# Two meetings of the engines at every stage's end, or one

## The chip, the cores and the metric

The kernel runs on one core of one Trainium2 chip. Time is the device time of one execution, in microseconds (us). Before the change the median of three runs is 4006.82 us (4006.79 to 4007.18).

## The reference

The reference is two transformer-like blocks of two layers each, one after the other, on 512 tokens of width 1024, in float32.

The first block puts 16 meta tokens ahead of the tokens. Its first layer mixes a differential attention (4 heads, relative bias) and a grouped attention with rotary positions (8 heads); its second layer is a windowed attention with learned sinks (16 heads, window 128). Each layer ends in a squared-ReLU MLP of width 4096.

```
for i in range(DEPTH):
    h = h + mixer_i(_rmsnorm(h, norm_attn[i]))
    h = h + _sq_relu_mlp(_rmsnorm(h, norm_mlp[i]), w_up[i], w_down[i])
return _rmsnorm(h, norm_final)[:, N_META:]
```

Each layer of the second block projects the input to the operands of an mLSTM (4 heads) and of a gated delta rule (8 heads), runs both over the sequence in chunks, gates and adds their outputs, and closes with a gated feed-forward part between two layer norms.

```
y = sigmoid(gate_a) * (ha @ w_branch_a) + sigmoid(gate_b) * (hb @ w_branch_b)
x = _layernorm(DEEPNORM_ALPHA * x + y @ w_out, ln1_g, ln1_b)
x = _layernorm(DEEPNORM_ALPHA * x + (silu(gt) * up) @ w_ffn_down, ln2_g, ln2_b)
```

## The kernel before, in words

The program is a row of stages. A stage is one call of `chain`, `norm`, `attend`, `mlstm`, `delta_rule` or `load_all`, or the store at the end. Each opens `stage(nc, name)` (line 71), which hands out buffers and semaphores through an object of class `Stage` (line 55), and inside it one `nc.Block()`, in which the program of each of the five engines is written: SP (the DMA queue), PE, ACT, DVE and POOL. Within a Block the engines are ordered only by the stage's own semaphores, which count up from zero.

The order of the stages, with the names used below: `qk0` (chain), `attA` (attention), `mlp0` (chain), `qk1`, `attC`, `mlp1`, `fin` (norm), `ld2` (loads of the second block's constants) make up the first block and the passage to the second. Behind `ld2` stands a Block without a stage of its own (line 2565), and then a loop of two passes (line 2574), one per layer of the second block: `lp` (load of the layer's parameters), `mqkv` (chain), `mlstm`, `branch_a` (chain), `cv` (chain), `delta`, `branch_b` (chain), `ln1` (norm), `ffn` (chain), `ln2` (norm). Last is `store`. That is 29 stages run: 8, twice 10, and 1.

A chain is a series of matrix products that share a stream of weights. SP brings blocks of weights into `raw`, ACT rounds them into the high part of `w` (lines 411 and 474), DVE computes the low part (lines 510 and 627), and PE multiplies (line 317) in three passes over high and low parts. The first two blocks of the next chain are sent by the chain before it (`send_first`, line 154), so a chain begins with ACT's cast at line 474, then DVE's subtraction at 627 (and 479 and 633 for the activations), then PE. A norm behind a chain that has summed its columns (`ln1`, `ln2`) begins with PE (line 724), as `mlstm` (line 2053) and `delta` (line 2342) do. `attA` and `attC` begin with ACT (line 1142), and PE follows at line 992.

Of the kernel before, what the change touches and what calls it, by code (L numbers as in the profile page):

```python
# [54 lines left out]
class Stage:  # L55

    def __init__(self, nc, name, stack):
        self.nc, self.name, self.stack, self.sems = nc, name, stack, []

    def sb(self, name, shape, dt=F32):
        return self.stack.enter_context(self.nc.sbuf_tensor(f"{self.name}_{name}", shape, dt))

    def sem(self, name):
        s = self.stack.enter_context(self.nc.semaphore(f"{self.name}_{name}"))
        self.sems.append(s)
        return s

@contextmanager  # L70
def stage(nc, name):

    with ExitStack() as stack:
        st = Stage(nc, name, stack)
        yield st
        if st.sems:
            engines = [nc.sync, nc.scalar, nc.vector, nc.tensor]
            for i, s in enumerate(st.sems):
                engines[i % 4].sem_clear(s)
            nc.all_engine_barrier()  # L80

def rolled(eng, n, unroll, body):
# [24 lines left out]
class WeightStream:  # L108
# [41 lines left out]
    def load(self, sp, dram, row, b, s, sem):  # L150
        n = dram.shape[2]
        sp.dma_start(self.raw[:, s, 0:n], dram[bass.ds(row + b, 1), :, :].rearrange("a p n -> (a p) n")).then_inc(sem, 16)
# [35 lines left out]
def chain(nc, ps, ws, name, gemms, whole=None, gain=None, squares=None, room=None, beside=None, tiles=TILES, whole_in=None):  # L188
# [9 lines left out]
    for g in gemms:  # L198
        g.b0, g.t0 = b0, t0
        g.unroll = TILES // g.tpb if tiles == TILES else g.n_blocks  # L200
        g.m0 = sum(f.tiles for f in gemms[:gemms.index(g)])
        b0, t0 = b0 + g.n_blocks, t0 + g.tiles + g.extra
    with stage(nc, name) as st:
        rows, (next_dram, next_row), before = ws.take(len(gemms))
        w = st.sb("w", [P, SLOTS, 2, wide], F32R)
# [64 lines left out]
        def enter(eng, i):  # L270

            eng.wait_ge(freed, tiles + gemms[i].t0)
            if i:
                for sem, count in ends(gemms[i - 1]):
                    eng.wait_ge(sem, count)
# [406 lines left out]
def norm(nc, ps, name, x, chunks, per_group, ones, mean, eps, gain_of, out=None, xs=None, total=None, bias_of=None):  # L682
# [10 lines left out]
    SQ = 4  # L693
    NB = 3
    with stage(nc, name) as st:
        sq = st.sb("sq", [P, SQ, n])
        inv = st.sb("inv", [P, 2, n])
# [104 lines left out]
def attend(nc, ps, name, qk, v, mix, mix_meta, ident, jobs, room, scratch=None, sinks=None, lam=None, spare=None, norm=None):  # L802
# [34 lines left out]
    def step_of(n):  # L837
        return divmod(n, NU)

    with stage(nc, name) as st:  # L840
        q_st = st.sb("q_st", [P, 2, L]) if spare is None else spare[:, 0:2, :]
        qm = None if window else st.sb("qm", [P, NJ, 32])
# [1707 lines left out]
def second_block(nc, ps, ws, a, x, gates_in):  # L2550
    with ExitStack() as ctx:
# [22 lines left out]
        with nc.Fori(0, LAYERS2) as layer:  # L2574
            load_all(nc, "lp", [(par[:, :], a["par2"][bass.ds(layer, 1), :, :].rearrange("a p n -> (a p) n"))])

            def ln(name, buf, total, g, b):
                norm(nc, ps, name, buf, KC, KC, ones, 1.0 / D, LN_EPS, lambda c: par[:, g + c:g + c + 1], out=x,
                     total=total, bias_of=lambda c: par[:, b + c:b + c + 1])
# [3 lines left out]
            def dense(name, src_x, kc, n_feat, evac, **kw):  # L2583
                return Dense(name, src_x, kc, 1, n_feat, evac, **kw)

            def parts(name, chunks):
                return nc.sbuf_tensor(name, [P, 2, chunks, SEQ], F32R)
# [40 lines left out]
            with parts("xs4", KC) as xs, parts("ff", per // P) as ff, \  # L2628
                 nc.sbuf_tensor("fo", [P, KC, SEQ], F32) as fo, nc.sbuf_tensor("total2", [P, SEQ], F32) as total:
                chain(nc, ps, ws, "ffn", [dense("up0", xs, KC, 2 * per, "glu", split=ff),  # L2630
                                          dense("dn0", ff, per // P, D, "residual", dst=fo, src=x),
                                          dense("up1", xs, KC, 2 * per, "glu", split=ff),
                                          dense("dn1", ff, per // P, D, "add", dst=fo, total=total[:, :])], whole=x)
                ln("ln2", fo, total[:, :], LN2_G, LN2_B)

def second_constants():
# [57 lines left out]
def program(nc, a, out):  # L2695

    with ExitStack() as ctx:
        x = ctx.enter_context(nc.sbuf_tensor("x", [P, KC, SEQ], F32))
        ps = ctx.enter_context(nc.psum_tensor("ps", [P, 8, 512], F32))
        ws = WeightStream(nc, ctx, a)  # L2700
        gates_in = ctx.enter_context(nc.semaphore("gates_in"))
        first_block(nc, ps, ws, a, x)
        second_block(nc, ps, ws, a, x, gates_in)
        with stage(nc, "store") as st:
            stored = st.sem("stored")
            with nc.Block() as block:
                @block.sync
                def _(sp):
                    sp.dma_start(out, x[:, :, :]).then_inc(stored, 16)
                    sp.wait_ge(stored, 16)  # L2710
                    sp.wait_ge(gates_in, 16 * (LAYERS2 + 1))
                    for sem in ws.first_in:
                        sp.wait_ge(sem, 16 * (ws.chains + 1))

# [17 lines left out]
```

## Time and profile before

| | before |
|---|---|
| median of three runs | 4006.82 us |
| profiled execution | 4006.81 us |
| its span, first to last instruction | 4005.0 us |
| mean granted TensorE clock | 0.952 |
| PE busy | 3748.0 us (94%) |
| DVE busy | 1852.3 us (46%) |
| ACT busy | 1194.7 us (30%) |
| DMA, mean rate over the span | 70 GB/s |

The span and the time differ by 1.8 us, which lies around the instructions. [...] "Busy" leaves out register, branch and semaphore instructions. The meetings and the clears are such instructions: they appear only when one asks for their line, under the queue names ACTq, DVEq, PEldq, SPq and POOLq, and in the timeline as idle time in front of the next stage's first work.

How many clears each stage's end has (line 79, by windows around the end), and which engine does the first work of the next stage that the others wait for:

| end of | at about us | clears on ACT | clears on PE | first in the next stage |
|---|---|---|---|---|
| qk0 | 140 | 13 | 13 | ACT |
| attA | 308 | 13 | 12 | ACT |
| mlp0 | 740 | 10 | 10 | ACT |
| qk1 | 815 | 4 | 3 | ACT |
| attC | 936 | 11 | 10 | ACT |
| mlp1 | 1335 | 9 | 9 | ACT |
| fin, ld2 | 1357, 1363 | 3, 1 | 2, 1 | SP, DVE |
| lp | 1368, 2689 | 0 | 0 | ACT, PE |
| mqkv | 1477, 2797 | 12 | 12 | PE |
| mlstm | 1536, 2855 | 4 | 3 | ACT |
| branch_a | 1676, 2995 | 6 | 5 | ACT |
| cv | 1836, 3154 | 8 | 8 | PE |
| delta | 2078, 3393 | 17 | 16 | ACT |
| branch_b | 2266, 3580 | 9 | 9 | PE |
| ln1 | 2291, 3606 | 3 | 2 | ACT |
| ffn | 2657, 3971 | 7 | 7 | PE |

### The profile page before, as it was taken

How to read it: one execution, taken by the hardware profiler on the slowest of the kernel's cores; microseconds unless marked ns; L12 is line 12 of the kernel's file. 1: busy time of each engine (PE TensorE's matmuls, PEld its weight loads, DVE VectorE, ACT ScalarE, POOL GpSimd, SP SyncE). 2: the span in 40 equal slices, each digit the busy share in tenths (PEclk: the TensorE clock that was granted, in tenths of full speed). 3: DMA queues.
4: the chain of work that ended last, by engine and by line, in shares of the span. 5: the costliest groups of instructions: out<-in, count | busy, mean ns of one | idle time of the engine just before them, and what ended most of it. 6: DMA issues, size and time to landing. Idle time of an engine off the chain costs nothing. (4 is left out here: it accounts for less than half of the span.)

```text
span 4005.0 us, 50543 instructions
## 1 busy us (share of the span) xinstructions
PE 3748.0 (94%) x20367; PEld 3097.4 (77%) x20367; DVE 1852.3 (46%) x2483; ACT 1194.7 (30%) x1741; POOL 165.4 (4%) x202
## 2 busy tenths in 40 slices
PE   8899999889999798999999899979899999989997
PEld 8659999866888586767888688858677788867885
DVE  6465434345534325266554533342526655454333
ACT  3253222244222243232232322224423223323222
POOL 0000000000000000002220000000000132000000
PEclk9799999989999899998999899989999899999998
DMA  3102222211222111220002122212122000212222
GB/s 130 43 2 85 95 85 95 73 36 64 99 98 98 63 58 63 84 84 22 1 27 95 61 100 96 87 67 74 53 85 84 32 1 9 103 63 97 98 90 83
DMA packets 48936, 278.88 MB, mean 70 GB/s; under 512 B 10133, under 2 KB 12693, under 8 KB 19418
## 3 DMA queue, kind: packets, MB, share of 16 engines
q1 hardware_dynamic: 48700, 275.88, 19.6%
q8 instruction: 145, 2.38, 0.2%
q14 instruction: 61, 0.50, 0.0%
q10 hardware_dynamic: 30, 0.13, 0.0%
HBM read 273.73 MB, written 2.22 MB: 69 GB/s over the span
## 5 line engine op out<-in xcount | busy, mean ns | idle before, releaser
L317 PE MATMUL ps<-xs,ffn_w 128*128 128x512 f32 x2112 | 483.5, 391 | 29.4 <-DVE xs L633 29.4
L317 PEld LDWEIGHTS ps<-xs,ffn_w 128*128 128x128 f32 x2112 | 399.2, 189 | 114.2 <-issue 31.0
L317 PE MATMUL ps<-u,mlp_w 128*128 128x264 f32 (+1 forms) x2880 | 455.2, 321 | 10.0 <-DVE u L633 10.0
L317 PEld LDWEIGHTS ps<-u,mlp_w 128*128 128x128 f32 x2880 | 416.3, 189 | 48.6 <-issue 10.9
L317 PE MATMUL ps<-hn,mlp_w 128*128 128x264 f32 (+1 forms) x2304 | 363.7, 320 | 0.0
L317 PEld LDWEIGHTS ps<-hn,mlp_w 128*128 128x128 f32 x2304 | 332.4, 188 | 30.4 <-issue 0.5
L317 PE MATMUL ps<-xs,cv_w 128*128 128x512 f32 x1152 | 278.5, 402 | 8.4 <-DVE cv_w L627 8.4
L317 PEld LDWEIGHTS ps<-xs,cv_w 128*128 128x128 f32 x1152 | 218.6, 191 | 75.1 <-issue 23.0
L317 PE MATMUL ps<-ff,ffn_w 128*128 128x512 f32 x1056 | 240.0, 389 | 0.0
L411 ACT CAST ffn_w<-raw 128x2048 fp32r<-128x2048 f32 (+1 forms) x74 | 124.0, 1676 | 373.7 <-PE ps L317 333.7
L317 PEld LDWEIGHTS ps<-ff,ffn_w 128*128 128x128 f32 x1056 | 198.2, 188 | 41.2
L510 DVE TENSOR_TENSOR mlp_w<-raw,mlp_w 128x2048 fp32r<-128x2048 f32 x70 | 160.5, 2293 | 105.9 <-ACT mlp_w L411 105.9
L317 PE MATMUL ps<-xs,branch_a_w 128*128 128x512 f32 x768 | 185.4, 404 | 18.3 <-DVE branch_a_w L627 18.3
L411 ACT CAST mlp_w<-raw 128x2048 fp32r<-128x2048 f32 x70 | 132.8, 1897 | 205.4 <-PE ps L317 176.3
L317 PE MATMUL ps<-hn,qk_w 128*128 128x264 f32 x1344 | 178.1, 295 | 16.9 <-DVE qk L562 10.2
L317 PEld LDWEIGHTS ps<-xs,branch_a_w 128*128 128x128 f32 x768 | 148.0, 193 | 56.0 <-issue 19.9
L317 PE MATMUL ps<-xs,branch_b_w 128*128 128x512 f32 x768 | 180.5, 396 | 10.9 <-DVE xs L633 10.9
L317 PEld LDWEIGHTS ps<-hn,qk_w 128*128 128x128 f32 x1344 | 174.2, 197 | 20.2 <-issue 19.5
L317 PEld LDWEIGHTS ps<-xs,branch_b_w 128*128 128x128 f32 x768 | 146.3, 191 | 45.4 <-issue 14.9
L317 PE MATMUL ps<-hbs,branch_b_w 128*128 128x512 f32 x768 | 174.7, 389 | 0.0
L2324 POOL TENSOR_TENSOR delta_nb<-delta_big_n,level_masks 128x512 f32<-128x512 f32 x112 | 143.6, 1297 | 613.8 <-DVE delta_big_n L2488 340.1
L317 PEld LDWEIGHTS ps<-hbs,branch_b_w 128*128 128x128 f32 x768 | 144.2, 188 | 29.9
(402 smaller groups left out, 5095.6 us busy)
## 6 DMA issues: line engine op xcount, KB each, us to landing
raw<-in_w_ffn_up SPq DMA_DIRECT2D x44, 1024.0 KB, 4.8
raw<-in_w_up SPq DMA_DIRECT2D x32, 1024.0 KB, 4.8
raw<-in_w_down SPq DMA_DIRECT2D x32, 1024.0 KB, 4.8
raw<-in_w_conv SPq DMA_DIRECT2D x24, 1024.0 KB, 4.8
raw<-in_w_ffn_down SPq DMA_DIRECT2D x32, 704.0 KB, 4.1
raw<-in_w_mqk SPq DMA_DIRECT2D x10, 1024.0 KB, 4.8
raw<-in_w_qk_even SPq DMA_DIRECT2D x9, 1024.0 KB, 4.8
raw<-in_w_mv SPq DMA_DIRECT2D x8, 1024.0 KB, 4.8
```

The lines of the kernel that those rows point to most:

```text
L317: ins = nc.tensor.matmul(bank(u)[:, h, :], w[:, s, wp, k * g.bw + j * P:k * g.bw + (j + 1) * P], g.xs[:, xp, k, h * n:(h + 1) * n], start= ...
L411: nc.scalar.copy(w[:, s, 0, 0:g.kc * g.bw], ws.raw[:, s, 0:g.kc * g.bw]).then_inc(g.s["high_done"], 1)
L510: nc.vector.tensor_tensor(w[:, s, 1, 0:g.kc * g.bw], ws.raw[:, s, 0:g.kc * g.bw], w[:, s, 0, 0:g.kc * g.bw].bitcast(F32), ALU.subtract).th ...
L2324: nc.gpsimd.tensor_tensor(f["nb"][:, :, :], f["big_n"][i % 2][:, :, :], level_masks[:, b:b + 1, :].to_broadcast([P, NCH, CHUNK]), ALU.mult ...
```

## The change

After the change a stage's end has the Block's own meeting and the clears, and no second meeting. The semaphores of a stage are kept on a stack of their own (`sem_stack`); their numbers are given back when the next stage has ended, by which time each engine has passed that stage's Block and with it the clears of the stage before. A new function `settle` does the second meeting and gives back what is left; it is called at the end of the loop's body and after `store`. So of the 29 second meetings run 3 remain (twice behind `ln2`, once behind `store`) and 26 are gone. The clears are the same in number and stand on the same engines at the same places.

```diff
--- before.py
+++ after.py
@@ -55,16 +55,28 @@
 class Stage:
 
 
+
+    earlier = []
+
     def __init__(self, nc, name, stack):
         self.nc, self.name, self.stack, self.sems = nc, name, stack, []
+        self.sem_stack = ExitStack()
 
     def sb(self, name, shape, dt=F32):
         return self.stack.enter_context(self.nc.sbuf_tensor(f"{self.name}_{name}", shape, dt))
 
     def sem(self, name):
-        s = self.stack.enter_context(self.nc.semaphore(f"{self.name}_{name}"))
+        s = self.sem_stack.enter_context(self.nc.semaphore(f"{self.name}_{name}"))
         self.sems.append(s)
         return s
+
+    def clear(self):
+        engines = [self.nc.sync, self.nc.scalar, self.nc.vector, self.nc.tensor]
+        for i, s in enumerate(self.sems):
+            engines[i % 4].sem_clear(s)
+        while self.earlier:
+            self.earlier.pop().close()
+        self.earlier.append(self.sem_stack)
 
 
 @contextmanager
@@ -73,11 +85,14 @@
     with ExitStack() as stack:
         st = Stage(nc, name, stack)
         yield st
-        if st.sems:
-            engines = [nc.sync, nc.scalar, nc.vector, nc.tensor]
-            for i, s in enumerate(st.sems):
-                engines[i % 4].sem_clear(s)
-            nc.all_engine_barrier()
+        st.clear()
+
+
+def settle(nc):
+
+    nc.all_engine_barrier()
+    while Stage.earlier:
+        Stage.earlier.pop().close()
 
 
 def rolled(eng, n, unroll, body):
@@ -2632,6 +2647,7 @@
                                           dense("up1", xs, KC, 2 * per, "glu", split=ff),
                                           dense("dn1", ff, per // P, D, "add", dst=fo, total=total[:, :])], whole=x)
                 ln("ln2", fo, total[:, :], LN2_G, LN2_B)
+            settle(nc)
 
 
 def second_constants():
@@ -2711,6 +2727,7 @@
                     sp.wait_ge(gates_in, 16 * (LAYERS2 + 1))
                     for sem in ws.first_in:
                         sp.wait_ge(sem, 16 * (ws.chains + 1))
+        settle(nc)
 
 
 def kernel(**inputs):
```

No instruction that works or clears changes its place in any engine's order; what goes is the wait. First ACT between `delta` and `branch_b`: the clears, the branch into the next chain's Block, a register instruction and the chain's first casts (`branch_b_w` is the chain's weights, `xs` the rounded activations). Before:

```order
L2310 UNCONDITIONAL_BRANCH
L79 ISA [waits barrier_Pool_Activation_PE_DVE_SP_release]
L79 ISA x16
L394 UNCONDITIONAL_BRANCH [waits barrier_Pool_Activation_PE_DVE_SP_release]
L471 ISA
L474 CAST branch_b_w<-raw 128x512 [waits first_in0]
L479 CAST xs<-x 128x512 x2
L474 CAST branch_b_w<-raw 128x512
```

After:

```order
L2325 UNCONDITIONAL_BRANCH
L76 ISA [waits barrier_Pool_Activation_PE_DVE_SP_release]
L76 ISA x16
L409 UNCONDITIONAL_BRANCH
L486 ISA
L489 CAST branch_b_w<-raw 128x512 [waits first_in0]
L494 CAST xs<-x 128x512 x2
L489 CAST branch_b_w<-raw 128x512
```

The branch into the next Block has lost its wait on the release semaphore of a meeting; the wait ahead of the first clear, which is that of the Block's own meeting, stands as it did.

Second PE between `mqkv` and `mlstm`, where `qk` holds the queries and keys and `ps` is the accumulator memory. Before:

```order
L281 UNCONDITIONAL_BRANCH
L79 ISA [waits barrier_Pool_Activation_PE_DVE_SP_release]
L79 ISA x11
L2045 UNCONDITIONAL_BRANCH [waits barrier_Pool_Activation_PE_DVE_SP_release]
L2053 MATMUL ps<-qk 128x512
L2053 MATMUL ps<-qk 128x384
L2053 MATMUL ps<-qk 128x128
L2053 MATMUL ps<-qk 128x256
```

After:

```order
L296 UNCONDITIONAL_BRANCH
L76 ISA [waits barrier_Pool_Activation_PE_DVE_SP_release]
L76 ISA x11
L2060 UNCONDITIONAL_BRANCH
L2068 MATMUL ps<-qk 128x512
L2068 MATMUL ps<-qk 128x384
L2068 MATMUL ps<-qk 128x128
L2068 MATMUL ps<-qk 128x256
```

Here too only the wait at the branch is gone, and PE still has its 12 clears ahead of the first matmul.

## Rows read from the trace of the kernel before

**Rows 1.** the page, part 1: busy us (share of the span) xinstructions, by engine

```profile
PE 3748.0 (94%) x20367; PEld 3097.4 (77%) x20367; DVE 1852.3 (46%) x2483; ACT 1194.7 (30%) x1741; POOL 165.4 (4%) x202
```

**Rows 2.** line 80, whole span: engine op xcount: ns min/median/max, first and last start us

```profile
L80 POOLq EVENT_SEMAPHORE  x58: 17/17/17, 141.6 to 4004.9; - x58
L80 PEldq DRAIN  x29: 8/13/134, 141.5 to 4004.8; - x29
```

**Rows 3.** line 79, whole span, same columns

```profile
L79 ACTq EVENT_SEMAPHORE_RANGE_CLEAR  x202: 41/41/46, 139.9 to 3997.4; - x101
L79 PEldq EVENT_SEMAPHORE_RANGE_CLEAR  x188: 56/56/63, 140.0 to 3997.5; - x188
```

**Rows 4.** line 281 (a chain's Block), 139.5 to 142 us, same columns

```profile
L281 ACTq EVENT_SEMAPHORE  x1: 17/17/17, 139.8 to 139.8; - x1
```

**Rows 5.** line 79, same window

```profile
L79 ACTq EVENT_SEMAPHORE_RANGE_CLEAR  x13: 41/41/46, 139.9 to 140.7; - x13
L79 DVEq EVENT_SEMAPHORE_RANGE_CLEAR  x13: 54/54/54, 139.9 to 140.9; - x13
L79 PEldq EVENT_SEMAPHORE_RANGE_CLEAR  x13: 56/56/63, 140.0 to 141.4; - x13
```

**Rows 6.** line 80, same window

```profile
L80 ACTq EVENT_SEMAPHORE  x1: 17/17/17, 141.7 to 141.7; - x1
```

**Rows 7.** timeline, 141.6 to 146 us: start us, us, engine line op tiles [idle before, releaser]

```profile
141.79 0.64 ACT L1142 ACTIVATE qk<-qk 128x528 f32<-128x528 f32 x1 [2.16 <-PEq L80]
142.49 2.13 PE L992 MATMUL ps<-qk 64*128 64x264 f32 x8 [3.63 <-ACT qk L1142]
```

**Rows 8.** line 79, 2078.2 to 2080.6 us (end of delta)

```profile
L79 ACTq EVENT_SEMAPHORE_RANGE_CLEAR  x17: 41/41/41, 2078.4 to 2079.5; - x17
L79 PEldq EVENT_SEMAPHORE_RANGE_CLEAR  x16: 56/56/56, 2078.5 to 2080.3; - x16
```

**Rows 9.** line 80, same window

```profile
L80 ACTq EVENT_SEMAPHORE  x1: 17/17/17, 2080.6 to 2080.6; - x1
```

**Rows 10.** timeline, 2080.3 to 2084.5 us

```profile
2082.87 2.05 PE L317 MATMUL ps<-xs,branch_b_w 128*128 128x512 f32 x4 [5.46 <-DVE xs L633]
```

**Rows 11.** line 79, 1476.5 to 1478.6 us (end of mqkv)

```profile
L79 PEldq EVENT_SEMAPHORE_RANGE_CLEAR  x12: 56/56/56, 1476.9 to 1478.2; - x12
```

**Rows 12.** timeline, 1478.3 to 1482 us

```profile
1478.65 3.75 PE L2053 MATMUL ps<-qk 128*128 128x512 f32 x6 [3.58 <-PEq L80]
1480.82 0.69 DVE L2131 SCALAR_TENSOR_TENSOR mlstm_w<-ps,mlstm_w 128x512 f32<-128x512 f32 x1 [0.87 <-PE ps L2053]
```

**Rows 13.** line 79, 2291.3 to 2292.1 us (end of ln1)

```profile
L79 ACTq EVENT_SEMAPHORE_RANGE_CLEAR  x3: 41/41/41, 2291.5 to 2291.6; - x3
L79 PEldq EVENT_SEMAPHORE_RANGE_CLEAR  x2: 56/56/56, 2291.6 to 2291.7; - x2
```

**Rows 14.** line 80, same window

```profile
L80 ACTq EVENT_SEMAPHORE  x1: 17/17/17, 2292.0 to 2292.0; - x1
```

**Rows 15.** line 79, 308 to 310.3 us (end of attA)

```profile
L79 ACTq EVENT_SEMAPHORE_RANGE_CLEAR  x13: 41/41/41, 308.2 to 309.3; - x13
```

**Rows 16.** timeline, PE, 812 to 820 us

```profile
816.36 2.46 PE L992 MATMUL ps<-qk,attC_q_st 64*128 64x256 f32 x16 [2.43 <-ACT attC_q_st L1142]
```

**Rows 17.** windows: stretch us, PE PEld DVE ACT POOL busy (x), PEclk, DMA share, GB/s

```profile
817.20:820.00 2.80, 1.62 (x8) 0.93 (x8) 0.00 (x0) 0.94 (x1) 0.00 (x0) 0.50 0.98 206
```

**Rows 18.** windows, the two layers

```profile
1368.80:2683.50 1314.70, 1238.92 (x6066) 1001.21 (x6066) 611.65 (x739) 387.70 (x532) 75.23 (x63) 0.96 0.19 66
2689.30:3997.70 1308.40, 1232.67 (x6066) 996.69 (x6066) 611.45 (x739) 387.68 (x532) 75.26 (x63) 0.96 0.19 66
```

**Rows 19.** windows, delta in either layer

```profile
1837.70:2078.30 240.60, 231.19 (x1712) 207.91 (x1712) 132.55 (x208) 63.76 (x145) 71.79 (x56) 0.92 0.00 1
3155.30:3392.50 237.20, 227.99 (x1712) 205.10 (x1712) 132.37 (x208) 63.75 (x145) 71.82 (x56) 0.94 0.00 1
```

## The prediction

> **What bounds the kernel now.** I read the page's busy shares first. PE is busy 3748.0 of 4005.0 us [rows 1], so no other engine limits the kernel in general, and a gain must come from time in which PE has nothing to do. Then I asked for the lines of the second meeting and of the clears. Line 80 shows POOL with 58 semaphore instructions (two for each meeting) and PE with 29 drains, so 29 second meetings are run [rows 2]. Line 79 shows 202 clears on ACT and 188 on PE [rows 3]. These rows are in no busy time, but PE stands still through them.
>
> The end of `qk0` shows the pattern. The Block's own meeting lets the engines go at 139.8 [rows 4]. ACT begins its 13 clears at 139.9 and the last at 140.7: 12 steps in 0.8 us, 0.067 us each. DVE's 13 take until 140.9 (0.083 each), PE's 13 until 141.4 (0.117 each) [rows 5]. The second meeting lets go at 141.7 [rows 6], and ACT, which has been through since 140.8, starts at 141.79; PE's first matmul, at 142.49, waits for ACT and not for the meeting [rows 7]. So the second meeting makes ACT wait for PE's slower clears. The reader should see the two different reasons for PE's idle time: in rows 7 the releaser is ACT, in rows 12 it is the queue at line 80 itself.
>
> **The change part by part.**
>
> *The wait.* 26 of 29 second meetings go. What one is worth depends on who is first in the next stage.
>
> Where ACT is first, ACT goes on one clear step after its last clear. At the end of `qk0` that is 141.7 − (140.7 + 0.067) = 0.93 us earlier [rows 5, 6]. At the end of `delta`, with 17 clears on ACT and 16 on PE, it is 2080.6 − (2079.5 + 0.067) = 1.03 us [rows 8, 9]. At the end of `ln1`, with 3 and 2, it is 2292.0 − (2291.6 + 0.067) = 0.33 us [rows 13, 14]. The three lie on one line: 0.29 + 0.117 × PE's clears − 0.067 × ACT's clears gives 0.94, 1.02 and 0.32. The next question is whether PE gains as much as ACT. At the opening of `branch_b` PE waits for DVE, which waits for ACT's casts [rows 10]; PE has cleared by 2080.3 + 0.117 = 2080.4, and would be wanted at 2082.87 − 1.03 = 2081.84, so its own clears are hidden. At the end of `qk0` it is close: PE is through at 141.4 + 0.117 = 141.5 and wanted at 142.49 − 0.93 = 141.56. So the gain of ACT reaches PE whole. There are 14 such ends: the six of `qk0`, `attA`, `mlp0`, `qk1`, `attC`, `mlp1`, with 57 clears on PE and 60 on ACT, and in each layer those of `mlstm`, `branch_a`, `delta`, `ln1`, with 26 and 30, by the table of ends. The sum is 14 × 0.29 + 0.117 × (57 + 52) − 0.067 × (60 + 60) = 4.1 + 12.8 − 8.0 = 8.8 us.
>
> Where PE is first, its own clears stay ahead of it. At the end of `mqkv` its last clear begins at 1478.2 and its first matmul at 1478.65 [rows 11, 12]; it could begin one step after the clear, at 1478.3, so 0.3 us earlier. DVE is waiting for that product at 1480.82 [rows 12], so it counts. Eight ends are of this kind (`mqkv`, `cv`, `branch_b`, `ffn`, twice): 8 × 0.3 = 2.4 us.
>
> Four ends have next to no clears (`fin`, `ld2`, and `lp` twice). I price them as the end of `ln1`, the nearest row, 0.33 each: 1.3 us.
>
> The sum is 8.8 + 2.4 + 1.3 = 12.5 us.
>
> *The clears.* The same number, on the same engines, at the same places: nothing. What was hidden behind the meeting and now is not is PE's 0.117 us step; where PE is first I have counted it.
>
> *The branch and the first instructions.* No row shows a branch directly behind a clear. At best it costs one clear step, 0.067 us, as I took it. The nearest dearer row is in the end of `attA`: ACT's 13 clears there run from 308.2 to 309.3 [rows 15], 0.3 us longer than the same 13 in rows 5, so an engine sometimes stands still in this code. If that stall met the first engine at each of the 26 ends behind its clears, it would take 26 × 0.3 = 7.8 us of the gain. I take 0 and keep the bound for the range. It can't be below nothing, since an engine doesn't overtake its own clears.
>
> *Other engines that start earlier.* SP, DVE and POOL run ahead too, POOL by the whole length of PE's clears. Their first work is a fill, a small copy or a transfer ahead of need; I count nothing, gain or loss, beyond the bound above.
>
> *`settle`.* The three calls have the price of the three meetings that stay: nothing.
>
> On what a meeting costs in itself, the rows show 0.3 us from PE's last clear to the release [rows 5, 6]. [...]
>
> **The clock.** The stages that a layer consists of are the same in both layers, and so are the counts of instructions, but the first takes 1314.7 us and the second 1308.4 [rows 18]. In `delta` alone it is 240.60 at a granted clock of 0.92 against 237.20 at 0.94 [rows 19]. So the places at which the clock falls and rises against the work differ between two equal passes, and that moves a layer by 6.3 us. The change shifts all later work by a growing amount, so it deals these places anew. I can't tell which way and take 0 for it. For the spread I take half of a layer's 6.3 us for each of three parts of about the same length, added as independent errors: 3.15 × 1.7 = 5.5 us.
>
> [...]
>
> **Rivals.**
>
> *PE's clears set the pace everywhere.* The first engine's lead is lost again (a stall in the code it now reaches early, or PE late). Each end is then worth only what it is for PE, 0.3 us: 26 × 0.3 = 7.8 us, giving 3999.0. For it speak the stall in rows 15 and the narrow 0.06 us at `qk0`; against it the 1.4 us of slack at `branch_b`.
>
> *Shorter idle keeps the clock up.* If at two ends the clock no longer fell, each worth what `delta` differs by, 240.60 − 237.20 = 3.4 us [rows 19], the time would be 3994.3 − 6.8 = 3987.5. [...]
>
> *The clock takes back more than the gain.* One mechanism: the shifted work meets the clock's changes at worse places, in the first block and both layers. Its price is the difference of the layers for each of the three parts, 3 × 6.3 = 18.9 us, giving 3994.3 + 18.9 = 4013.2. It decides from 12.5 us on, two of the three parts. Against it: the first layer already has the dearer places, and can as well gain 6.3.
>
> *The meeting goes but nothing is late by it.* If something else held the next stages back, say the weights, the time would stay at 4006.8. Against it, line 80 is named as PE's releaser in rows 12, and in rows 7 ACT's idle time ends with the release.
>
> **How the numbers follow.** The profiled execution took 4006.81 us, its span is 4005.0, and it stands 0.01 below the median, so the sum is taken from it directly: 4006.8 − 12.5 = 3994.3. What a measurement of this kernel can tell from no change is about 0.2%, 8 us.
>
> Chances: forecast 0.65 (0.55 of it over 8 us faster, 0.10 within), PE's pace 0.13 (0.05 faster, 0.07 within, 0.01 slower), clock kept up 0.12 (faster), clock takes it back 0.06 (0.04 slower, 0.02 within), nothing happens 0.04 (within). Faster 0.72, within 0.23, slower 0.05. The forecast's own range is 12.5 ± 7, 3987 to 4001. For 8 in 10 I take 3985 to 4002: below it a tail of the clock, above it the clock's bad case, no effect, and the part of the pace case that meets a bad clock.
>
> **What would show it.** In the profile after, the second meeting's line has 3 drains on PE and not 29; the clears are still 202 and 188. ACT's idle time ahead of the chains' first cast is shorter by 0.9 us at `qk0` and 1.0 at `delta`, and PE's first matmul with it. At `mlstm`, `delta` and the norms PE begins 0.3 us earlier. Stages compared one by one, from the Block's meeting to the next one's, are shorter by these amounts plus a difference of whole us where the granted clock differs. The forecast is wrong if ACT's first work is early and PE's is not, or if stages away from their ends grow.

## The result, and the profile after

The kernel after takes 3975.07 us (median of four runs, 3971.19 to 3982.78), the kernel before 4007.0 beside it (four runs). The ratio is 0.9921 with an interval from 0.9904 to 0.9939: 32 us less, where 12.5 were forecast. Beside the experiments below the kernel before was run 59 times more, on four chips, from 3988.45 to 4012.15 us with a median of 4002.9; the three runs at hand for the prediction, within 0.4 us of one another, were no measure of that spread. Against 4002.9 the difference is 28 us.

The second meetings that are left, and the clears, in the kernel after (line: its engine, operation, count, ns, first and last start):

```profile
L93 PEldq DRAIN  x3: 8/13/13, 2661.2 to 3976.5; - x3
```

```profile
L76 ACTq EVENT_SEMAPHORE_RANGE_CLEAR  x202: 41/41/46, 140.2 to 3968.3; - x101
L76 PEldq EVENT_SEMAPHORE_RANGE_CLEAR  x188: 56/56/62, 140.2 to 3968.4; - x188
```

3 drains for 29 and the clears as they were [rows 2, 3]. PE's busy time on the page fell by 16 us [rows 1], though the matmuls are the same 20367:

```profile
PE 3731.6 (94%) x20367; PEld 3085.2 (78%) x20367; DVE 1851.6 (47%) x2483; ACT 1194.5 (30%) x1741; POOL 165.6 (4%) x202
```

At the end of `qk0` the Block's meeting lets go at 140.1 (it was 139.8 [rows 4]), the clears follow, and ACT no longer waits for PE's:

```profile
L296 ACTq EVENT_SEMAPHORE  x1: 17/17/17, 140.1 to 140.1; - x1
```

```profile
L76 ACTq EVENT_SEMAPHORE_RANGE_CLEAR  x13: 41/41/46, 140.2 to 141.0; - x13
L76 PEldq EVENT_SEMAPHORE_RANGE_CLEAR  x13: 56/56/62, 140.2 to 141.7; - x13
```

In the timeline ACT's first work and the first matmul of `attA`:

```profile
141.06 0.64 ACT L1157 ACTIVATE qk<-qk 128x528 f32<-128x528 f32 x1 [1.16 <-PEq L296]
141.80 2.13 PE L1007 MATMUL ps<-qk 64*128 64x264 f32 x8 [2.67 <-ACT qk L1157]
```

From the Block's meeting to ACT is 1.0 us where it was 2.0, to PE 1.75 where it was 2.71 [rows 7]. `branch_b` and `mlstm` in the same view:

```profile
2061.65 1.62 PE L332 MATMUL ps<-xs,branch_b_w 128*128 128x512 f32 x3 [4.36 <-DVE xs L648]
```

```profile
1468.61 2.74 PE L2068 MATMUL ps<-qk 128*128 128x512 f32 x5 [3.29 <-issue]
```

PE's idle time before `branch_b` fell from 5.46 to 4.36 us [rows 10], before `mlstm` from 3.58 to 3.29 [rows 12]. So the openings did what the sum says. The rest is in the stages' interiors: all that lies between a stage's first matmul and the next Block's meeting. `attA` and `branch_b` as a whole, before (stretch, busy times with counts, granted clock, DMA):

```profile
139.77:308.12 168.35, 149.34 (x879) 91.23 (x879) 102.30 (x278) 79.13 (x199) 7.27 (x34) 0.85 0.05 14
2078.28:2265.70 187.42, 181.22 (x784) 148.01 (x784) 96.32 (x110) 53.28 (x56) 0.09 (x1) 0.98 0.26 93
```

and after:

```profile
140.04:299.71 159.67, 140.25 (x879) 84.16 (x879) 102.02 (x278) 78.94 (x199) 7.28 (x34) 0.90 0.05 15
2058.16:2245.03 186.87, 181.77 (x784) 148.33 (x784) 96.31 (x110) 53.25 (x56) 0.09 (x1) 0.98 0.26 93
```

`attA` is shorter by 8.7 us, of which its opening is 1.0; the granted clock is 0.90 for 0.85. `branch_b` is shorter by 0.55 us although its opening is shorter by 1.1. `delta` in both layers, after:

```profile
1823.17:2058.16 234.99, 224.86 (x1712) 202.43 (x1712) 132.25 (x208) 63.73 (x145) 71.89 (x56) 0.95 0.00 1
3130.50:3365.47 234.97, 224.88 (x1712) 202.43 (x1712) 132.27 (x208) 63.74 (x145) 71.86 (x56) 0.95 0.00 1
```

Against 240.60 and 237.20 measured to the same end from a point 1.3 us inside, or 241.91 and 238.49 from meeting to meeting [rows 19], this is 6.9 and 3.5 us less, with 0.3 us of opening. Inside `delta` of the first layer, three stretches in it, before and after (the first two at the same distance from its start, the third where the clock falls late in the stage):

```profile
1836.40:1879.40 43.00, 38.22 (x192) 31.10 (x193) 24.18 (x36) 9.38 (x21) 10.76 (x9) 0.72 0.00 1
1915.00:1930.00 15.00, 13.81 (x70) 10.80 (x69) 7.79 (x12) 1.32 (x3) 4.09 (x5) 0.77 0.01 2
1975.00:1990.00 15.00, 14.95 (x81) 12.30 (x82) 6.49 (x10) 2.36 (x5) 4.79 (x5) 0.77 0.01 1
```

```profile
1823.20:1866.20 43.00, 38.52 (x223) 31.84 (x224) 25.29 (x38) 11.61 (x27) 12.65 (x10) 0.80 0.00 1
1901.80:1916.80 15.00, 15.00 (x115) 13.07 (x114) 7.99 (x13) 4.12 (x10) 5.00 (x4) 1.00 0.01 1
1955.00:1970.00 15.00, 14.95 (x82) 12.31 (x82) 6.36 (x10) 2.50 (x5) 4.94 (x4) 0.77 0.00 0
```

The second place ran at 0.77 of the clock before and at 1.00 after, with 115 matmuls done in 15 us for 70; the first at 0.72 and 0.80; the third at 0.77 both times, but it begins 7 us nearer to the stage's start. The two layers, finally, are now alike [rows 18]:

```profile
1359.30:2661.00 1301.70, 1230.17 (x6066) 995.00 (x6066) 611.28 (x739) 387.67 (x532) 75.23 (x63) 0.96 0.19 66
2665.90:3968.40 1302.50, 1230.84 (x6066) 995.36 (x6066) 611.35 (x739) 387.69 (x532) 75.24 (x63) 0.96 0.19 66
```

From Block meeting to Block meeting, the spans differ by 28.3 us. By openings it is 9.6 us at the 14 ends with ACT first, 2.2 at the 8 with PE first and 1.3 at the four short ones, together 13.1. Outside the openings, `attA` gave 7.7, the two `delta` 6.6 and 3.2, the two `ln2` 1.3 each, the first `mlstm` 1.8 and `fin` 1.2; `attC` took back 3.4, and all others together 4.5. The `ln2` of the first layer, before and after:

```profile
2657.20:2683.00 25.80, 11.25 (x18) 4.34 (x18) 13.62 (x17) 12.27 (x18) 0.10 (x1) 0.69 0.00 1
```

```profile
2636.60:2660.80 24.20, 9.95 (x18) 3.88 (x18) 13.62 (x17) 12.27 (x18) 0.10 (x1) 0.79 0.00 0
```

What these stages share is the time at the low clock. Added up from the trace's record of the granted clock, the time at 0.5 went from 37.5 to 23.9 us in `delta` of the first layer and from 30.7 to 23.9 in the second, and up from 37.5 to 44.4 in `attC`. Half of each difference is 6.8, 3.4 and -3.4 us, where the interiors moved by 6.6, 3.2 and -3.4. That it is half goes with PE's pace at the opening of `branch_b` in the kernel before: 9 matmuls in the 3.4 us from 2083.2 at a clock of 0.50, 17 in the 3.4 us from 2087.0 at 1.00. In `attA` the time at 0.5 went from 51.2 to 31.7, half of which is 9.7 for 7.7; in the kernel before PE was busy in 43.5 of the 51.2. So the surplus is time at the low clock; why there was less of it is what the experiments ask.

### The profile page after: what moved, and what is told of

Its sections match the earlier page's. It is cut to its first block and busy times, and to the rows that moved or that the text cites. A ratio compares the mean times of both kernels' runs of the same rounds, so it can differ in the third digit from the quotient of the medians.

```text
span 3976.7 us, 50257 instructions
## 1 busy us (share of the span) xinstructions
PE 3731.6 (94%) x20367; PEld 3085.2 (78%) x20367; DVE 1851.6 (47%) x2483; ACT 1194.5 (30%) x1741; POOL 165.6 (4%) x202
## 5 line engine op out<-in xcount | busy, mean ns | idle before, releaser
L332 PEld LDWEIGHTS ps<-hn,qk_w 128*128 128x128 f32 x1344 | 173.7, 197 | 19.4 <-issue 18.7
```

What stands on the lines that cost most here:

```text
L332: ins = nc.tensor.matmul(bank(u)[:, h, :], w[:, s, wp, k * g.bw + j * P:k * g.bw + (j + 1) * P], g.xs[:, xp, k, h * n:(h + 1) * n], start= ...
```

## The experiments

All are compared by stage, from one Block meeting to the next. The extra meetings have no clears between them, so they only add a wait for all engines. Each kernel has one profile, while the runs of one kernel spread over some 2 to 26 us; so stage times show what can happen, and medians and intervals what usually does.

A warning on all that follows: an added wait is not the only thing that shifts the work. All kernels have the same instructions up to the Block's meeting behind `qk0`, yet in the ten profiles without a wait in front this meeting comes at 139.8 to 142.2 us. With one, three and six meetings in front it comes at 141.5, 142.9 and 142.2 in the kernel before, and at 141.3, 143.0 and 142.7 in the kernel after, though the first matmul of the kernel before starts, as meant, at 7.0, 7.9 and 9.0 for 6.9. The stage `lp` of the second layer, a load, takes 4.7 to 8.7 us over all profiles, again with no edit in it. So an added wait changes where the work stands against the clock's changes (its place, below), but so does each execution by itself.

**Where the work stands against the clock.** Three meetings more, ahead of the first stage of the kernel before; the same for the kernel after:

```diff
+        for _ in range(3):
+            nc.all_engine_barrier()
         first_block(nc, ps, ws, a, x)
```

> The kernel before, with three more meetings of the engines ahead of the first stage and nothing else. A meeting without clears costs 0.33 us (end of lp), so all work starts some 1.0 us later and is otherwise the same. Theory 1 (where the work stands against the clock's changes decides the surplus over 12.5 us): the time is not 4007.8 but off it by several us in either direction, and the stages attA and delta, from Block meeting to Block meeting, differ from 168.3, 241.9 and 238.5 us by more than 2 us, with the time spent at 0.5 of the clock. Theory 2 (the engines' staggered start itself makes attA and delta shorter): 4007.8 within 1 us, all stages as before within 0.5 us.

Measured: 3997.53 us (ten runs, 3993.37 to 4003.57), though it waits 1 us longer than the kernel before, which had 4001.9 in the same job. The ratio, 0.9993 with an interval from 0.9983 to 1.0004, doesn't tell the two apart, and the profiled run, 3993.9, is the third fastest of the ten; what counts here is the stages. `attA`, and `delta` in either layer:

```profile
142.90:305.60 162.70, 141.61 (x879) 85.64 (x879) 102.14 (x278) 79.01 (x199) 7.27 (x34) 0.91 0.05 15
1830.20:2065.40 235.20, 224.84 (x1712) 202.39 (x1712) 132.29 (x208) 63.74 (x145) 71.85 (x56) 0.95 0.00 1
3144.30:3379.60 235.30, 224.80 (x1712) 202.40 (x1712) 132.29 (x208) 63.73 (x145) 71.86 (x56) 0.95 0.00 1
```

`attA` 162.6 for 168.3 and both `delta` 235.2, the value of the kernel after, with no meeting removed. The stages are as theory 1 has them, and against theory 2: these times can be had without the change. The granted clock of `delta`, 0.95 as in the kernel after, goes with it, and the time at the low clock is 23.9 us as there.

> The kernel after, with the same three meetings ahead of the first stage. Theory 1: the stages' openings (Block meeting to first matmul) are as in the kernel after, but attA and delta differ from 159.7, 235.0 and 235.0 by more than 2 us in at least one case, and the time is off 3976 by several us. Theory 2: 3976 within 1 us beyond the spread of the kernel after, attA 159.7, delta 235.0.

Measured: 3980.05 us (3975.57 to 3988.71). The openings are those of the kernel after, `attA` is 162.9 for 159.7, `attC` 120.1 for 123.7, both `delta` 235.0. So `attA` and `attC` moved by 3 us each in opposite directions; `delta` did not.

> The kernel after with the second meeting put back at the end of qk0 alone. The opening of attA goes back from 1.75 to 2.71 us. Theory 1: attA changes by the clock, to anything between 159 and 170 us, and delta too can change though nothing was touched there. Theory 2: attA goes back to 168.3 us as a whole, delta stays at 235.0, the time rises by 8.7 us.

Its edit:

```diff
         st.clear()
+        if name in ('qk0',):
+            settle(nc)
```

Measured: 3984.94 us (3977.86 to 3986.46). `attA`'s opening went back to 2.68 us, but `attA` as a whole took 162.3, not 168.3: 6 us less than before with the same opening, and `delta` 235.3 and 235.1. By stages theory 2 falls again. The median alone would not have told: it is 9.9 us above that of the kernel after, near theory 2's 8.7, but only 4.9 above `after_d3` of the same job.

**The same with six meetings, and with one.** Six were added to both kernels in the same way:

> The kernel before with six more meetings ahead of the first stage, 2.0 us. Theory 1: neither 4009 nor a fixed time: attA between 160 and 170 us and delta between 235 and 242. If the two times of delta seen so far (235 in the kernel after and in the one with three meetings, 238.5 to 241.9 in the profiled run before) are chances of the place, either can come. If they are not, delta is 241.9 and 238.5.

Measured: 3995.66 us (3983.93 to 4009.77, nine runs), `attA` 168.5, and `delta`:

```profile
1835.70:2074.10 238.40, 227.92 (x1712) 205.05 (x1712) 132.57 (x208) 63.82 (x145) 71.83 (x56) 0.94 0.00 1
3149.90:3381.10 231.20, 220.25 (x1712) 198.35 (x1712) 132.36 (x208) 63.84 (x145) 71.78 (x56) 0.97 0.00 1
```

A third value, 231.2. With the clears as they are, the times of `delta` seen in the study stand on steps: 231.2 to 231.8, 235.0 to 235.3, 238.3 to 238.5 and 241.9. The time at the low clock goes with them: 13.7 to 17.1 us, 23.9, 27.3 to 32.1 and 37.5.

> The kernel after with six more meetings ahead of the first stage, 2.0 us. The openings as in the kernel after. Against the kernel before with the same six meetings, the openings give 13 us; what the difference is beyond that is the clock's. Theory 1: attA anywhere from 159 to 170 us; the median difference of the pair within 13 plus or minus 8 us. Theory 2 (the surplus of 15 us comes from the change itself): the difference of the pair is 28 us again.

Measured: 3976.28 us (3975.65 to 3977.22), `attA` 159.9, `delta` 235.0 and 231.8. The difference of the pair is 19.4 us.

> The kernel before with one more meeting (0.33 us) ahead of the first stage. Theory (the times of attA and delta are drawn anew with any shift, and the kernel before has a poor draw): a median below 4003 although a wait was added, as with three and six meetings (3997.5, 3995.7). Rival (only large shifts matter): 4003.3 and delta again 241.9 and 238.5.

> The kernel after with one more meeting ahead of the first stage. Its pair with the kernel before and one meeting gives a third difference beside 17.4 (three meetings, medians 3997.5 and 3980.1) and 19.4 (six, 3995.7 and 3976.3). Theory (13 us from the openings, a few more from the clock): a difference of 13 to 22 us. Rival (28 to 32 us is the change's own): a difference near 30.

Measured: 3996.75 (3992.13 to 3999.94) and 3981.87 us (3979.43 to 3983.57), a difference of 14.9. Under one meeting of 0.33 us the kernel before had `delta` of the first layer at 235.3 for 241.9 and a ratio of 0.9983 (0.9972 to 0.9993) to itself without it; with six meetings that ratio was 0.9979 (0.9962 to 0.9997). The three pairs under a common shift differ by 14.9, 17.5 and 19.4 us, the pair without a shift by 28 to 32. Both of its kernels have a part in that: unshifted, the kernel before stands some 6 us above its shifted medians (4002.9 for 3995.7 to 3997.5), and the kernel after, with only four runs, some 4 us below the mean of its own (3975.1 for 3976.3 to 3981.9).

**A shift in front of `delta` alone.** Two meetings more at the end of `cv` in the kernel before:

```diff
             nc.all_engine_barrier()
+            for _ in range({'cv': 2}.get(name, 0)):
+                nc.all_engine_barrier()
```

> The kernel before, with two more meetings at the end of cv in both layers, so delta starts 0.65 us later against all that is before it. Theory 1 (the time of delta is decided by where its work stands against the clock's changes): delta is not 241.9 and 238.5 plus 0.65 but falls to some 235 to 236 us in at least one layer, with the time at 0.5 of the clock down from 37.5 to some 24 us. Rival (delta is short only where the engines start it staggered, or when the whole program lies differently): 242.5 and 239.1.

Measured: 3993.88 us (3984.91 to 4006.01), and `delta`, its longer opening included:

```profile
1833.70:2072.10 238.40, 226.33 (x1712) 203.82 (x1712) 131.95 (x208) 63.74 (x145) 71.84 (x56) 0.94 0.00 1
3147.70:3379.40 231.70, 220.11 (x1712) 198.16 (x1712) 132.31 (x208) 63.73 (x145) 71.77 (x56) 0.97 0.00 1
```

In the first layer 3.4 us less than before and in the second 6.7 less. Not the 235 that I named, but the steps and the direction of theory 1, and not the rival's 242.5 and 239.1. The median fell by 9 us on 1.3 us of added waiting (ratio 0.9975, 0.996 to 0.999).

**How much of an opening reaches the stage.** Three meetings more at the end of `delta` (`{'delta': 3}` in the edit above):

> The kernel before, with three more meetings at the end of delta in both layers: the opening of branch_b (Block meeting to first matmul) grows from 4.59 to some 5.6 us. [...] If the later start also moves the clock's rise by a step, branch_b grows by more than 1.0 us.

Measured: 4001.38 us (3995.83 to 4018.99). The opening of `branch_b` is 5.61 and 5.58 us for 4.59, so 1.0 longer, and the stage:

```profile
2069.30:2257.20 187.90, 180.72 (x784) 147.60 (x784) 96.32 (x110) 53.26 (x56) 0.09 (x1) 0.98 0.26 93
3386.80:3574.80 188.00, 180.76 (x784) 147.65 (x784) 96.31 (x110) 53.25 (x56) 0.09 (x1) 0.98 0.26 93
```

187.94 and 187.95 to two places, against 187.41 and 187.39: 0.54 us longer. Half of the opening's 1.0 us reaches the stage and not the whole, in this direction as in the other, where 1.1 us off the opening took 0.55 off the stage. In the trace the clock rises 8.6 us after the Block's meeting in the kernel before, in the kernel after and here (8.5 to 8.6 in both layers), while PE starts 4.6, 3.5 and 5.6 us after it: so the rise does not move with PE's start, and a later start leaves fewer matmuls at the low clock: 10 and 9 (first and second layer) begin ahead of the rise in the kernel before, 12 and 12 in the kernel after, 7 and 7 here. The median, 0.9998 of that of the kernel before (0.9983 to 1.0013), shows no change.

**The two kinds of ends apart.** The condition of `after_meet_qk0` with other names:

> The second meeting is gone only at the ends of mqkv, cv, branch_b and ffn, where PE begins the next stage; 18 of the 26 stay. Openings: mlstm 1.69, delta 1.15, ln1 1.3 to 1.4, ln2 1.02, all others as before: 2.2 us less in sum. Theory (a small shift of an opening can move the clock's rise by a step): ln2 falls from 25.8 to 24.2 in both layers, 1.3 us each beyond its opening, and nothing else changes but attA and delta by their steps of 3.4 us. Rival: ln2 was shorter since the stages before it were also shifted; then it stays near 25.5.

Measured: 3986.05 us (3984.07 to 3997.56, nine runs). Openings as expected. `ln2` fell to 24.0 us in both layers. `delta` was 235.0 and 231.7, as the expectation allows. But `attC`, where nothing was changed, took 129.7 us for 120.7, with 58.0 us at the low clock for 37.5. Up to the end of `mqkv` this kernel has the order and the meetings of the kernel before, with no wait added: so 9 us in one stage came without an edit. The profiled run, 3997.56, is the slowest of the nine, 9 us above the next.

> The second meeting is gone only at the 14 ends where ACT begins the next stage. Openings: 9.6 us less in sum. branch_b 186.9 and ffn 365.9 in both layers (half of their openings' 1.1 and 0.36 given back and more), mlp1 and cv likewise; ln2 stays at 25.8, its opening being as before. If the two halves add up, the median is 4002 - 9.6 plus what the clock gives, and the two differences together make that of the kernel after.

Measured: 3982.86 us (3979.24 to 3986.56). Openings and `branch_b` (186.9) as expected, but `ln2` also fell, to 24.3, with its opening unchanged:

```profile
2634.40:2658.70 24.30, 9.79 (x18) 3.90 (x18) 13.62 (x17) 12.27 (x18) 0.10 (x1) 0.79 0.00 1
```

So my reason for `ln2` was wrong: its step doesn't need its own opening to move. Both halves are below the kernel before of their job (4004.0) by more than their openings, 18 and 21 us against 2.2 and 9.6, and together by more than the whole change. As they stand the halves don't add. At equal clock (worked out below) they are 7 and 11 us below, and do.

**What is left of a stage's end.** The clears on other engines:

```diff
-        engines = [self.nc.sync, self.nc.scalar, self.nc.vector, self.nc.tensor]
+        engines = [self.nc.sync, self.nc.gpsimd]
         for i, s in enumerate(self.sems):
-            engines[i % 4].sem_clear(s)
+            engines[i % 2].sem_clear(s)
```

> The kernel after with all clears dealt to SP and POOL in place of SP, ACT, DVE and PE. At the end of qk0 each of the two then has 26 or 27. If the clears of the first engine are what is left of the price of a stage's end: where ACT is first the opening is shorter by 0.067 us per clear that ACT had (60 and twice 30 clears: 8.0 us), where PE is first by 0.117 us per clear of PE (72 clears: 8.4 us), so 16 us below the kernel after, some 3959, with the clock's part on top. Rival: SP and POOL with 26 clears each (1.5 us at SP's 0.057) now come late with the first DMAs of attA, or the next Block's meeting waits for POOL: gain under 8 us.

Measured: 3959.79 us (3957.8 to 3961.18), ratio to before 0.9892 (0.9876 to 0.9909). The openings are 0.83 us at `attA` (1.75 in the kernel after), 2.37 at `branch_b` (3.49), 0.16 at `mlstm`, `delta`, `ln1` and `ln2` (1.69 to 1.02). The sum over all is 17.6 us, for 16.4 expected, and the median is 15 lower than that of the kernel after. The price per clear holds.

In the next kernel `engines` begins with `self.nc.vector` at `qk0` and `qk1`:

> The kernel with the clears on SP and POOL, but at the ends of qk0 and qk1 on DVE and POOL, so that SP issues the bias loads of attA and attC at once. With the clears on SP they are issued at 143.6, 1.6 us after the release; DVE, which waits for the first of them, then has some 1.5 us less to wait while it clears 26 or 27 semaphores in 2.2 us. Expected: attA shorter by 0 to 1.5 us against the kernel with SP and POOL, all other stages the same, 3958.5 give or take the clock's 4 us. Rival: the first scores on PE, not the bias, are what DVE waits for: no change beyond the clock's steps.

Measured: 3972.61 us (3970.95 to 3979.08), 13 us more than without that edit, or 11 if each is taken against the kernel before of its own job. The bias does come sooner: DVE's first work on the scores begins 3.8 us after the Block's meeting for 5.5. But `attA` is 162.8 for 163.0, so that brings nothing that shows. The rest is far from the edit; `delta` and `branch_b`, first with the clears on SP and POOL, then in this kernel:

```profile
1815.20:2050.00 234.80, 224.03 (x1712) 201.74 (x1712) 131.93 (x208) 63.73 (x145) 71.81 (x56) 0.95 0.00 1
2050.00:2234.90 184.90, 180.96 (x784) 147.82 (x784) 96.32 (x110) 53.27 (x56) 0.09 (x1) 0.99 0.27 94
```

```profile
1817.10:2056.20 239.10, 228.72 (x1712) 205.74 (x1712) 131.85 (x208) 63.80 (x145) 71.77 (x56) 0.93 0.00 1
2056.20:2243.80 187.60, 183.65 (x784) 149.70 (x784) 96.41 (x110) 53.27 (x56) 0.09 (x1) 0.97 0.26 93
```

The same code takes 4.3 and 2.7 us more, at clocks of 0.93 and 0.97 for 0.95 and 0.99. Taken twice, for the two layers, that is 14 us. It is the effect of the slower rival of the prediction, the clock taking a gain back, though this kernel is still 31 us below the kernel before. That the edit brought it on is not shown: three runs, and places that move without an edit.

Last, one instruction for each run of neighbouring numbers, on POOL:

```diff
-        for i, s in enumerate(self.sems):
-            engines[i % 4].sem_clear(s)
+        numbers, first = sorted(s.num for s in self.sems), 0
+        for i, n in enumerate(numbers):
+            if i + 1 == len(numbers) or numbers[i + 1] != n + 1:
+                self.nc.gpsimd.sem_clear(range(numbers[first], n + 1))
+                first = i + 1
```

> The kernel after, but each run of neighbouring semaphore numbers is cleared by one instruction over the range, 1 to 4 per end, all on POOL; SP, ACT, DVE and PE clear none. If the clears of an engine that works first are what was left of a stage's end, the openings are those of the kernel with the clears on SP and POOL (0.83 at attA, 0.16 where PE is first), and SP and POOL are not late either. Time 3959 by that, with 4 us either way from the clock's steps in attA, attC and delta, up to 13 us if it falls on such places as the kernel with the clears of qk0 and qk1 on DVE.

Measured: 3955.85 us (3948.51 to 3956.64), ratio to before 0.9883 (0.9863 to 0.9902), the lowest of all and below both kernels of the case. The clears that are left:

```profile
L77 POOLq EVENT_SEMAPHORE_RANGE_CLEAR  x53: 44/88/330, 141.7 to 3954.2; - x53
```

53 instructions for 799. The openings are those of the kernel with SP and POOL, so what was left were the clears on the engines that work first. The ranges themselves brought no more that shows: the median is 3.9 us lower, in another job, and of the 4.6 us between the two profiles 3.4 are the load of `lp` in the second layer.

## Why the prediction was wrong

**Its steps for the ends were right.** 26 meetings gone, clears unchanged. With ACT first 9.6 us, forecast 8.8; at `qk0` 0.96 for 0.93, at `delta` 1.10 for 1.03, at `ln1` 0.36 for 0.33. With PE first 2.2 for 2.4. The short ends 1.3 for 1.3. Together 13.1 for 12.5.

**The bound on the first instructions** was not needed: at no end of the 14 with ACT first is the opening shorter by less than the formula gives. At the end of `attA`, where the bound came from, ACT's clears again take 1.1 us, and the gain there is 0.86 us where the formula has 0.82. The rival that PE's clears set the pace fell with it.

**The step that failed is "The clock".** It took 0 for the shift of the work against the clock's changes, and 5.5 us for its spread. Outside the openings the profiled pair differs by −15.2 us (13.1 − 28.3), nearly three times that spread, by steps of 3.4 us in `delta` and as large ones in `attA`, and the time at the low clock went with them. The reasoning that the places are dealt anew was right: the kernel before with 0.33, 1 and 2 us of pure waiting in front runs at 3996.8, 3997.5 and 3995.7 where it had 4002.9. Against the kernel before of the same job the first and the last of these are clear of no change, the second is not. What failed was its size, and a cause was left out: single executions deal the places too, and `attC` moved by 9 us with nothing changed. I took the size from the two layers, which stand in one run one behind the other, and left `attA` out, a stage with one chance in a run: 168.3 us before, 159.7 after. And a mean of 0 from a single execution assumes that this one stands in a middling place, which the profile can't say. It stood in a poor one: both `delta` on high steps (241.9, 238.5), `attA` at its longest but 0.2 us. The profile after drew the shortest `attA` of all. That the two fell so far apart was luck in the main; only a part of the 15.2 us can be the change's own. One of the prediction's own signs of being wrong came with it: `attC`, away from its ends, grew by 3.4 us.

How far single executions of one kernel differ could not be read from the three runs, which lie within 0.39 us. The 59 runs lie within 23.7 us, with mean granted clocks that go with the time (0.959 at 3988.45, 0.953 at 4012.15).

**The gain of an opening** I let reach the stage whole. At `branch_b` half of it arrives, by the pair itself and by the experiment on it; at `ffn` nothing does (365.9 us for 365.8 in both layers, with an opening 0.36 shorter). I had the evidence, a clock of 0.50 behind the end of `qk1` [rows 17], and did not ask what a start that is 1 us earlier is worth at that clock. That error goes the other way and is small beside the first.

**What the change itself is worth.** The pairs under a common shift give 14.9, 17.5 and 19.4 us. A straight line through the 59 runs of the kernel before has 2.5 us for each 0.001 of the mean granted clock, and at equal clock the four kernels with the change (shifted by 0, 1, 3, 6 meetings) lie below it by 18, 14, 15 and 14 us. The line takes out any gain that the change itself makes through the clock, so it leans low; and the three pairs differ among themselves by no more than the scatter of 3 to 10 runs can give. So some 15 to 19 us are lasting, and the rest up to 28 or 32 is where the two kernels happened to stand. The lasting part is not the openings' 13.1 alone, since not all of that reaches the stages. `ln2`'s step, 1.3 us in each layer, came in every kernel with the change and in both halves of it and in none that only waits longer. `attA` may have a part too: it took 162.3 to 168.6 us in the eight profiles with the second meeting in front of it and 159.7 to 162.9 in the five without it and with the clears as they were, in the mean 4.6 us apart, of which the opening is 1.0. And `delta` of the first layer is at 235.0 to 235.3 in all six profiles in which the meeting before it is gone and the clears are as they were, and at 231.2 to 241.9 in the seven that have it. So theory 2 fails as the account of the whole surplus, but a part of it is not excluded. How the lasting part divides is not settled: it would take many more profiles.

**The rivals.** "Shorter idle keeps the clock up" has the right sign, but the clock falls at the ends as it did: at `branch_b` it is low for 6.8 us in both kernels. Before `attC` it was at 0.50 within 1 us of an idle time of only 2.43 us [rows 16, 17], and the kernel after still has 2.67 ahead of `attA`, 3.29 ahead of `mlstm` and 4.36 ahead of `branch_b`. In `ln2`, though, the first stretch at the low clock got shorter, from 6.8 to 3.4 us in both layers, which goes with the 1.3 us each; as that came with `ln2`'s own opening unchanged too, its idle time alone is not the reason. "The clock takes back more than the gain" did not come for this change; what comes nearest is the 11 to 13 us between the kernels `sp_pool_clears` and `tuned_clears`. "Nothing is late by it" fell.

## What to carry to other kernels

Price a meeting by what each engine would do without it: the engine that works first gains its wait for the slowest, less its own clears (at the 14 ends with ACT first 8.8 us by that sum, 9.6 measured). If semaphores must be cleared, clear them on an engine that has nothing to do next; that was worth another 15 us here, and 19 with one instruction for each range. And before a change of some 10 us is judged, run both kernels many times, and with a few meetings in front: if that moves either by as much, compare under several shifts and by stage, with more than one profile.

## What the runs showed of the hardware

At the end of `qk0`, in rows of 13, a clear of one semaphore took 0.117 us of PE's time, 0.083 of DVE's and 0.067 of ACT's [rows 5]. In `range_clears` 53 instructions over ranges, of 44 to 330 ns with a median of 88, did the work of 799.

The same 1712 matmuls of `delta` took 231.2, 235.0, 238.5 or 241.9 us, the granted clock being 0.97, 0.95, 0.94 and 0.92. The last turned into the second in a profile with a third of a microsecond of waiting added 1800 us earlier; that this wait did it is not shown, since the places move by themselves as well.

With one meeting more in front the kernel before had a median of 3996.8 us for 4002.6 in the same job (ratio 0.9983, 0.9972 to 0.9993).

The clock dropped once after an idle time of PE of only 2.43 us [rows 16]: by the trace's record it was 1.0 until 817.1 us, 0.8 us after that idle time ended, and then 0.5 [rows 17].

One stage differed by 9 us between two profiles with the same instructions up to its end: `attC` took 120.7 and 129.7 us, with 37.5 and 58.0 us at the low clock.
